# Decoder trunk of four layers: the order in which TensorE visits an expert pair, and the way dense weight slots are held and used

## The diff under test

TensorE now does all 128-column work of a pair in one stretch (`turn`, `put` of the pair before the last, `turn_pick`, both halves of `more`) between the `gate` products and the `up` products, and the `down` products of the pair before move in among the `up` products; PSUM bank 6 takes `turn_pick` and the second half of `more`. The order in which expert slots are streamed follows. A dense slot is now used for token tile 0 and at once for token tile 1 and given up after that. With that, later dense slots of a layer cycle through four raw places and three high ones, which leaves two raw places and one high place free; these, one new place of 1 MB (`spare`) and the bias place receive five expert slots while dense slots are still being loaded. The points where ScalarE and VectorE split slots, and their order of small steps in a pair, are adapted.

```diff
+def dense_places():
+
+    raws, highs = [], []
+    for layer, (first, proj, _) in enumerate(slot_starts()):
+        if layer:
+            raws += range(4)
+            highs += range(4)
+        for s in range(proj - first + 1):
+            raws.append((4, 5, 0, 1)[s] if s < 4 else (2, 3, 0, 1)[s % 4])
+            highs.append(s % 4 if s < 8 else 1 + (s - 5) % 3)
+    return [*raws, *range(4)], [*highs, *range(4)]
+
+
+RAW_OF, HIGH_OF = dense_places()
+
+
+def dense_before(n, place_of, skipped=()):
+
+    earlier = [m for m in range(n) if place_of[m] == place_of[n] and m not in skipped]
+    return earlier[-1] if earlier else None
+
+
+def split_after(n):
+
+    starts = slot_starts()
+    start = max(first for first, _, _ in starts if first <= n)
+    return n - 2 if 8 <= n - start < starts[[f for f, _, _ in starts].index(start)][1] - start else n - 3
...
-            parts = [gate[0], gate[1], down[0], gate[2], down[1], gate[3], *up]
+            parts = [*gate, *up[:2], down[0], up[2], down[1], up[3]]
...
+EARLY_FROM = 8
...
-        raw = [("raw", (n - i) % RING) for i in range(RING)]
-        high = [("high", (n - i) % HIGH) for i in range(HIGH)]
+        raw, high = [("raw", i) for i in range(RING)], [("high", i) for i in range(HIGH)]
+        tail = [("high", HIGH_OF[n - 3 + i]) for i in range(3)]
         work = [("work", i) for i in range(4)]
         early, late = {0: (work, []), 1: (work[2:], work[:2]), 2: (work[:3], work[3:])}[layer % 3]
-        ring = [("bias", 0), *early, raw[5], raw[4], high[0], raw[3], high[3], raw[2], high[2], raw[1], high[1], *late, ("norm", 0),
-                raw[0], ("x", 0)]
+        ring = [("bias", 0), ("spare", 0), raw[4], raw[5], high[0], *early, raw[3], tail[0], raw[0], tail[1], raw[1], tail[2], *late,
+                ("norm", 0), raw[2], ("x", 0)]
...
-        given_up = {high[i]: AT[p, "down", 1] for i, p in enumerate(LATER[:3])}
-        at_end = [*raw[:1:-1], raw[1], raw[0], *high[3:], *work, ("x", 0)]
+        given_up = {high[i + 1]: AT[p, "down", 1] for i, p in enumerate(LATER[:3])}
+        at_end = [*raw, high[0], *work, ("x", 0)]
...
+                     "spare": sb("expert_spare", 1, SLOT),
...
-            def load(L, n):
-                gate = starts[L][2]
-                if gate <= n < gate + RING:
-                    sp.wait_ge(experts_used, last_use(L, ("raw", n % RING)))
-                elif n >= RING:
-                    sp.wait_ge(weights_used, n - RING + 1)
-                sp.dma_start(raw[:, n % RING, :], A["slots"][n]).then_inc(slot_full[n % RING], 16)
+            def load(n):
+                at, m = RAW_OF[n], dense_before(n, RAW_OF)
+                between = [L for L in range(DEPTH) if m is not None and m < starts[L][2] <= n]
+                if between:
+                    sp.wait_ge(experts_used, last_use(between[-1], ("raw", at)))
+                elif m is not None:
+                    sp.wait_ge(weights_used, m + 1)
+                sp.dma_start(raw[:, at, :], A["slots"][n]).then_inc(slot_full[at], 16)
...
+            def load_expert(L, k):
+                p, part, i = STREAM[k]
+                wait_place(L, k)
+                sp.dma_start(expert_slot(L, k), A["experts"][L, p, ROW[part] + i]
+                             ).then_inc(expert_full[places[L][k]], 16)
+
             sp.dma_start(ident, A["const"][:, 0:P]).then_inc(s_ident, 16)
             load_x(0)
             for L in range(DEPTH):
                 n_mixer, n_proj, n_gate = starts[L]
+                n_early = 5
                 for n in range(n_mixer + (2 if L else 0), n_gate):
-                    load(L - 1 if L else 0, n)
+                    load(n)
+                    i = n - n_mixer - EARLY_FROM
+                    if 0 <= i < n_early:
+                        load_expert(L, load_order[L][i])
                     if n == 2:
                         load_x(1)
                     if n == 5:
                         sp.dma_start(const[:, P:], A["const"][:, P:]).then_inc(s_const, 16)
-                for k in load_order[L]:
-                    p, part, i = STREAM[k]
-                    wait_place(L, k)
-                    sp.dma_start(expert_slot(L, k), A["experts"][L, p, ROW[part] + i]
-                                 ).then_inc(expert_full[places[L][k]], 16)
+                for k in load_order[L][n_early:]:
...
+                    load_expert(L, k)
                 for n in range(n_gate, n_gate + (6 if L + 1 < DEPTH else 4)):
-                    load(L, n)
+                    load(n)
...
-            def project_group(L, q):
-                for t in range(T):
-                    for i in range(4):
+            def project_half(L, q, c):
+                for i in range(2 * c, 2 * c + 2):
+                    for t in range(T):
                         project_slot(L, q, t, i)
...
-            def rows_group(n, count, lhs, q, t, done):
-                for i in range(min(4, count)):
-                    rows_slot(n, count, lhs, q, t, i, done)
-
-            def last_group(L, n, count, lhs, q, first=0):
-
-                for i in range(first, 4):
-                    if i == 3 and L % 3:
-                        transpose_tile(3 * L + 1, 0)
-                    rows_slot(n, count, lhs, q, 1, i, mix_done)
-                if L % 3 == 0:
-                    transpose_tile(3 * L + 1, 0)
+            def rows_both(n, count, lhs, s):
+                for t in range(T):
+                    rows_slot(n, count, lhs, s // 4, t, s % 4, mix_done)
+
+            def last_rows(L, n, count, lhs):
+
+                for t in range(T):
+                    for i in range(1, 4):
+                        rows_slot(n, count, lhs, count // 4 - 1, t, i, mix_done)
+                transpose_tile(3 * L + 1, 0)
...
-                def more(p, half):
+                def gathered(p, half):
+
+                    return 16 * L + 4 * (p // 2 + 1) + p % 2 * 2 + half + 1
+
+                def more(p):
                     if p // 2 + 1 < NG:
-                        pe.wait_ge(place_ready, PAIRS * L + p + half)
-                        gather(p // 2 + 1, p % 2 * 2 + half, 7)
+                        if p:
+                            pe.wait_ge(xg_ready, gathered(p - 1, 0))
+                        gather(p // 2 + 1, p % 2 * 2, 7)
+                        if p:
+                            pe.wait_ge(place_ready, PAIRS * L + p + 1)
+                        gather(p // 2 + 1, p % 2 * 2 + 1, 6)
...
                 def turn_pick(p):
-                    if p // 2 + 1 < NG:
-                        pe.wait_ge(xg_ready, 16 * L + 4 * (p // 2 + 1) + p % 2 * 2 + 1)
                     pe.wait_ge(pw_ready, PAIRS * L + p + 1)
                     for t in range(T):
-                        last = nc.tensor.transpose(psum[:, 7, t * P:(t + 1) * P], pw[:, t, :], ident[:, :])
+                        last = nc.tensor.transpose(psum[:, 6, t * P:(t + 1) * P], pw[:, t, :], ident[:, :])
                     last.then_inc(place_in_psum, 1)
...
-                more(0, 0)
+                more(0)
                 for s in range(4):
                     if s == 2:
+                        pe.wait_ge(xg_ready, gathered(0, 1))
                         turn_pick(0)
-                    if s == 3:
-                        more(0, 1)
                     wide(0, "up", 5, s)
                 for p in range(1, PAIRS):
                     last_pair = p == PAIRS - 1
                     if p % 2 == 0:
                         pe.wait_ge(xg_ready, 16 * L + 4 * (p // 2 + 1))
                     pe.wait_ge(silu_ready, PAIRS * L + p)
-                    wide(p, "gate", 4, 0)
+                    for s in range(4):
+                        wide(p, "gate", 4, s)
                     turn(p - 1)
-                    wide(p, "gate", 4, 1)
+                    if p > 1:
+                        put(p - 2)
+                    else:
+                        pe.wait_ge(place_ready, PAIRS * L + p)
+                    turn_pick(p)
+                    more(p)
                     pe.wait_ge(ht_ready, PAIRS * L + p)
-                    if not last_pair:
-                        if p > 1:
-                            pe.wait_ge(y_ready, 2 * (PAIRS * L + p - 1))
-                        down(p - 1, 0, 6)
-                    wide(p, "gate", 4, 2)
-                    if not last_pair:
-                        pe.wait_ge(y_ready, 2 * (PAIRS * L + p) - 1)
-                        down(p - 1, 1, 6)
-                    wide(p, "gate", 4, 3)
-                    if not last_pair:
-                        put(p - 1)
-                        more(p, 0)
                     wide(p, "up", 5, 0)
                     wide(p, "up", 5, 1)
                     if last_pair:
-                        pe.wait_ge(place_ready, PAIRS * L + p)
-                    turn_pick(p)
-                    wide(p, "up", 5, 2)
-                    if last_pair:
-                        pe.wait_ge(y_ready, 2 * (PAIRS * L + p - 1))
```

(155 more changed lines are left out.)

86 lines of the change are left out of this document (43 added, 43 removed).

## The computation

```python
for i in range(DEPTH):                       # DEPTH = 4
    mix = (conv, retention, sgu)[i % 3](x)   # dense projections in and out
    x = _layer_norm(ALPHA * x + mix, ln_g[i, 0], ln_b[i, 0])
    ffn = _moe(x, router_w, router_b, moe_w_gate[i], moe_w_up[i], moe_w_down[i])
    x = _layer_norm(ALPHA * x + ffn, ln_g[i, 1], ln_b[i, 1])
    emb = p[i] @ ple_w_proj[i]
    gate = jax.nn.sigmoid(x @ ple_w_gate[i] + ple_b_gate[i])
    x = x + gate * emb

# _moe, with top 2 of 16 experts chosen per token; combine holds their weights
for e in range(N_EXPERTS):                   # D_EXPERT = 512
    he = jax.nn.silu(hf @ w_gate[e]) * (hf @ w_up[e])
    y = y + combine[:, e:e + 1] * (he @ w_down[e])
```

## Where the time went without the edit

| | us |
|---|---|
| median of 3 runs | 1684.28 |
| profiled execution, its own time | 1684.41 |
| span of its profile | 1682.6 |
| TensorE matmuls busy | 1638.7 (97%) |
| TensorE weight loads busy (overlaps) | 950.3 (56%) |
| VectorE busy | 693.5 (41%) |
| ScalarE busy | 460.5 (27%) |
| data moved | 534.43 MB, mean 318 GB/s |

### One profiled run, no edit

One profiled execution on the slowest core, in us unless ns is written; L12 is line 12 of the kernel. 1 busy time (PEld: TensorE's weight loads), 2 busy tenths in 40 slices (PEclk: granted clock), 3 DMA queues, 4 the chain that ended last, 5 costly groups with the idle time before them and its releaser, 6 DMA issues.

```text
span 1682.6 us, 17775 instructions
## 1 busy us (share of the span) xinstructions
PE 1638.7 (97%) x7484; PEld 950.3 (56%) x7484; DVE 693.5 (41%) x1028; ACT 460.5 (27%) x550; POOL 47.1 (3%) x48
## 2 busy tenths in 40 slices
PE   7999999999999999999999999999999999999998
PEld 6864343368777644333688777534334786443335
DVE  4571111194657621111856754411114657211117
ACT  5521111144433211111444342211112552111112
POOL 0000000110000000001010000000001000000010
PEclk9999999999999999999999999999999999999999
DMA  7499999955433899999544355999998549999992
GB/s 289 183 396 369 422 421 422 420 197 220 160 141 139 355 422 420 422 420 421 231 184 186 140 197 203 421 402 420 421 420 335 187 170 395 362 423 420 422 419 106
DMA packets 75146, 534.43 MB, mean 318 GB/s; under 512 B 8976, under 2 KB 9136, under 8 KB 10544
## 3 DMA queue, kind: packets, MB, share of 16 engines
q1 hardware_dynamic: 73728, 530.96, 77.6%
q0 software_dynamic: 1328, 2.21, 0.4%
HBM read 532.08 MB, written 1.05 MB: 317 GB/s over the span
## 4 chain that ended last, share of the span: by engine, by line
PE 84%; DVE 9%; DMA 5%; ACT 2%; issue 1%; SPq 0%; DVEq 0%; ACTq 0%
PE psum L966 37%; PE psum L580 10%; PE psum L582 10%; PE psum L581 10%; PE psum L958 4%; PE psum L976 4%; DMA raw<-in_experts 3%; PE psum L724 3%; PE psum L591 2%; DVE w_lo L1474 2%; ACT w_hi L1179 1%; DVE work_r L1474 1%; DMA raw<-in_slots 1%; PE psum L1031 1%; PE psum L855 1%
## 5 line engine op out<-in xcount | busy, mean ns | idle before, releaser
L1474 DVE TENSOR_TENSOR w_lo<-raw,w_hi 128x2048 fp32r<-128x2048 f32 x116 | 262.1, 2287 | 159.6 <-ACT w_hi L1179 155.1
L580 PE MATMUL psum<-w_hi,xT_hi 128*128 128x512 f32 x640 | 254.8, 398 | 7.4 <-DVE w_lo L1474 6.6
L582 PE MATMUL psum<-w_hi,xT_lo 128*128 128x512 f32 x640 | 249.8, 390 | 0.0
L581 PE MATMUL psum<-w_lo,xT_hi 128*128 128x512 f32 x640 | 249.6, 390 | 0.0
L1179 ACT ACTIVATE w_hi<-raw 128x2048 fp32r<-128x2048 f32 x116 | 216.7, 1909 | 57.8 <-PE psum L582 51.8
L1179 ACT ACTIVATE work<-psum 128x512 f32<-128x512 f32 x156 | 91.0, 593 | 396.5 <-PE psum L582 206.7
L966 PE MATMUL psum<-raw,xg 128*64 128x512 f32 x744 | 176.0, 597 | 0.0
L580 PEld LDWEIGHTS psum<-w_hi,xT_hi 128*128 128x128 f32 x640 | 120.6, 188 | 37.1 <-issue 7.6
L581 PEld LDWEIGHTS psum<-w_lo,xT_hi 128*128 128x128 f32 x640 | 120.7, 189 | 25.7 <-issue 1.2
L582 PEld LDWEIGHTS psum<-w_hi,xT_lo 128*128 128x128 f32 x640 | 120.4, 188 | 25.5
L1179 ACT ACTIVATE xg<-psum 128x512 f32<-128x512 f32 x72 | 42.5, 597 | 268.0 <-PE psum L958 239.0
(11 more groups left out here) (169 smaller groups left out, 1668.9 us busy)
## 6 DMA issues: line engine op xcount, KB each, us to landing
raw<-in_experts SPq DMA_DIRECT2D x144, 1024.0 KB, 15.3
raw<-in_slots SPq DMA_DIRECT2D x120, 1024.0 KB, 4.9
expert_work<-in_experts SPq DMA_DIRECT2D x100, 1024.0 KB, 16.2
expert_high<-in_experts SPq DMA_DIRECT2D x64, 1024.0 KB, 13.1
expert_bias<-in_experts SPq DMA_DIRECT2D x24, 1024.0 KB, 14.1
x<-in_experts SPq DMA_DIRECT2D x24, 1024.0 KB, 16.2
expert_norm<-in_experts SPq DMA_DIRECT2D x20, 1024.0 KB, 15.3
expert_y<-in_experts SPq DMA_DIRECT2D x4, 1024.0 KB, 16.3
```

The source lines that it names most:

```text
L580: mm(out, lhs[0], rhs[0], start=start, stop=False)
L581: mm(out, lhs[0], rhs[1], start=False, stop=False)
L582: return mm(out, lhs[1], rhs[0], start=False, stop=stop)
L1474: return tt(lo, whole, hi.bitcast(F), ALU.subtract)
```

## Expected

The prediction took TensorE and the weight stream to run neck and neck in the expert phase. It summed 1684.3 - 26.6 (fewer column-width switches) + 1 (new stalls) to about 1658.5 us, range 1641 to 1675 us.

## Timing with the edit

The edit saved 1.2% of the run time.

The changed kernel takes 1663.61 us (median of 4 runs, 1662.28 to 1664.86) against 1684.62 us for the kernel before on the same chip: ratio 0.988, 95% interval 0.9867 to 0.9892. The spans of the two profiles are 1682.6 and 1660.5 us, 22.1 us apart. The same landmarks in both traces cut them into stages: a mixer goes from the transposes of the layer's embedding input (four matmuls of `turn_p`) to the first gather of the expert phase, and an expert phase from there to the filler matmuls ahead of the gate.

What follows compares the result with a forecast made beforehand.

Steps and rivals of the forecast that it cites:

- Fewer switches between 64- and 128-column matmuls save TensorE time: Expert pairs: fewer round trips between narrow and wide matmuls save 6.65 us a layer, 26.6 us for four.
- round trip: TensorE in an expert pair: entering the narrow kind (about 0.15 us) and the wide kind (0.20 us), 0.35 us together.
- The stream would cover it: Weight stream: five expert slots loaded in the dense phase give up to 12.4 us lead a layer, covering the 6.65 us.
- The dense phase would keep its time, with 1 us of new stalls: Mixers: matmuls kept, 5.4 us feed per slot against 4.20 us splitting, three high places suffice; about 1 us net stalls.
- The way to the slower side: Mixers: ScalarE and VectorE split too late for shorter rings, 50 us added, about 1708 us; slower had chance 0.08.

Runs made afterwards that it cites:

- The regrouping by itself: Kernel before with only the changed's order of work inside an expert pair; dense use, places and load order as before: 1682.02 us against 1683.32 us, ratio 0.9993.

## Looking back

### Why the time came out where it did

The forecast was 1658.5 us, and the kernel takes 1663.6 us against 1684.6 us. That the total is close is luck: two errors cancelled. The pairs and the weight stream were to give 26.6 us and gave 8.3 us; the dense part was to cost 1 us and gave 14.2 us. Only the first step below held. (The forecast's own sum, 1684.3 - 26.6 + 1, is 1658.7 us.)

**The main cause of the gain is the new use of dense slots.** With the work inside a pair put back as before, and the dense part kept, the kernel took 1668.9 us against 1683.3 us: the dense part alone gives 14.4 of the 21.0 us.

**Fewer switches between 64- and 128-column matmuls save TensorE time: right, about a quarter too large.** The prediction put a round trip at 0.35 us and the sum at 6.65 us a layer, 26.6 us in all. A pair of layer 1 went from 26.29 to 25.47 us with three round trips less, 0.27 us each: an entry into the narrow kind cost 0.15 us as assumed, one into the wide kind 0.12 us and not 0.20 us. The traces have 32 entries into the narrow kind in an expert phase before and 13 after, 19 fewer, as counted. With half of each later expert load left out, so that the stream never binds, an expert phase took 214.2 us with the old order and 208.8 us with the new one: 5.4 us a layer, 21.6 us in all. The Trainium skill, "TensorEngine Tiling (Array Packing)", Key Properties, says that changing the tiling mode drains TensorE. The traces agree that a switch costs time: 5.4 us for 19 round trips is 0.28 us each.

**The stream would cover it: wrong, and the step that failed hardest.** The prediction counted five slots loaded in the dense phase as up to 12.4 us of lead a layer. The lead in fact grew by one slot. In the trace of before the last expert slot of layer 1 that TensorE waits for lands 196.8 us after the first gather (788.07 - 591.27), in the trace of after the same slot of the stream 193.9 us (776.27 - 582.37): 2.9 us, about one load of 2.49 us. (The 140 GB/s that it took for the dense phase is one stretch of layer 2; over the whole mixer of layer 1 the trace of before has 205 GB/s.) An expert phase starts with every place filled or on its way in both kernels (in layer 1, 19 loads issued ahead of the first gather before and 20 after), so what sets the lead is how many places there are, 19 before and 20 after, and when those last come free. The early loads make up for something that the same change takes away: with a ring of four raw places instead of six the last dense load can only go out later. SyncE's queue turned to the loads behind the dense ones, in the kernel before and in the changed one, at

```profile
546.91 0.43 SPq L478 DMA_DIRECT2D expert_bias<-in_experts  x1
```

```profile
549.74 0.91 SPq L513 DMA_DIRECT2D expert_work<-in_experts  x2
```

which is 44.4 us before the first gather there (591.27) and 32.6 us here (582.37). With the early loads moved behind the dense ones the kernel took 1696.1 us; without the one new 1 MB place, 1672.1 us. The early loads are needed to stand still, and the new place is the net gain: with it the expert phases take 851.6 us, without it 861.4 us, hardly other than before (859.9 us).

So the stream, and not TensorE, sets how long a phase is. With half of each later load left out the phases took 856.9 us in the kernel before and 835.2 us in the changed one (the layer whose first gather happened to run at the full clock counted like the others). With whole loads they take 859.9 and 851.6 us, 3.0 and 16.4 us more, of which 1.2 us of the 16.4 us is a slower clock at one gather and the rest waiting. So 13.4 of the 21.6 us that TensorE saves are lost again, and the 8.2 us left are the 8.3 us by which the expert phases shrank. The regrouping by itself, on the kernel before, changed nothing that can be measured: 1682.0 us against 1683.3 us (interval of the ratio 0.9983 to 1.0003), with 32 waits for expert slots. The Trainium skill, "DMA: Bandwidth & Descriptors", Specifications, has 435 GB/s as the ceiling of the fabric into SBUF and about 358 GB/s as the limit of HBM for one core. The traces show 420 to 422 GB/s held from HBM through each expert phase, with this core alone at work, so the first agrees and the second did not bind here, and the measurement decides. At 358 GB/s a slot would take 2.93 us, an estimate from that page.

**The dense phase would keep its time, with 1 us of new stalls: wrong.** The mixers shrank from 651.2 to 637.0 us, and they do so with the dense part alone (636.9 us). The prediction saw three high places where there had been four, and compared the mean cost of a split (4.20 us on ScalarE and VectorE together) with the mean feed of a slot (5.4 us). It did not ask when places come free, nor what else the two engines do between splits. Before, four slots were used for token tile 0 first, and none was given up for 11 us (48 matmuls, 0.23 us apart); then all four were given up 2.7 us apart, and the splits came in a burst. In the mixer of layer 1 VectorE had a rotation step of 1.22 us between two splits of 2.29 us, 3.5 us a slot, while TensorE needed the next slot 2.7 us after the last. Used slot by slot, a place comes free every 5.4 us, and there is room for both.

The waits at `w_lo` themselves are the small part. Ahead of the last product of each mixer TensorE's waits come to 12.3 us in the trace of before and 6.1 us in that of after, and only 1.6 us of the 12.3 us, in four waits, are for `w_lo` (0 of the 6.1 us). The others are for small results of the mixer, ahead of which a split of a weight slot stood in several cases in the order of ScalarE or VectorE. The chain ahead of the longest wait of layer 3, before:

```profile
1389.93 1.90 ACT w_hi L1179
1391.84 0.53 ACT work_r L1179
...
1392.38 0.70 DVE work_r L1474
```

and at the same place after, where no split stands in it:

```profile
1371.00 1.89 DVE work L1644 x3
1372.89 0.61 DVE work_r L1520
```

TensorE was idle for 1.95 us there before and for 1.30 us after, and layer 0 has the same pair of waits. The wait also cost clock: before, the granted clock was 0.57 over the next 3.9 us and matmuls started 0.43 us apart instead of 0.23 us; after, it stayed at 1.00 (third number from the end of each line, busy times by engine ahead of it):

```profile
1393.10:1397.00 3.90, 3.87 (x10) 3.05 (x11) 3.80 (x5) 2.72 (x3) 0.00 (x0) 0.57 1.00 378
```

```profile
1373.50:1377.50 4.00, 3.96 (x17) 3.23 (x18) 2.78 (x5) 2.50 (x3) 0.00 (x0) 1.00 0.30 127
```

The mixers have three such stretches before (layers 0, 2 and 3) and one after (layer 2), each worth 1.6 us. This part of the gain does not stand in every execution: with the regrouping alone, where the mixers are those of before, the mixer of layer 0 had the same wait of 1.95 us and kept a granted clock of 1.00, and it took 102.9 us instead of 104.5 us.

In each of the long mixers a further 2.3 us lie behind the last product, and they are a matter of order and not of places: VectorE split the transposed tile 0 ahead of the last tile's layer norm before, and behind it after. The waits (6.2 us, and some 1.4 us hidden in records), the clock (3.2 us) and these 4.5 us are 15.3 us, against 14.2 us measured; other stretches are the difference. No run took the parts of the dense change apart: using a slot for both tiles at once, the moved points of splitting and the later transposition of tile 0 all came together, so what each is worth alone is not shown.

**The way to the slower side** (splits too late for the shorter rings) did not set the time. In the changed mixer of layer 1 TensorE is busy without a gap. It shows at one place, in layer 2, where a split of 1.90 us on ScalarE now stands ahead of a small step and one wait grew from 1.90 to 2.84 us.

### What to carry to other kernels

Where two resources end a stage together, as TensorE and the weight stream did here, price a saving on one by the slack of the other, and count that slack in places that are free early, not in loads issued early: loads moved ahead fill the same places, and only one more place of 1 MB was worth 2.4 us a layer. For a ring between a producer and a consumer compare not mean rates but the times at which places come free, and what else the producer has to do in between: a consumer that gives up four places at a time gets splits in bursts, and here most of the loss was small steps that stood behind them. A busy share of 97% hides waits when records are longer than the distance between starts; compare starts.

### What the runs showed of the hardware that I had not expected

The record of a narrow matmul is 0.592 us long while two of them start every 0.42 to 0.43 us, so 0.17 to 0.20 us of each wait is hidden: the list of waits gave 9.4 us in 19 waits where the starts give 12.9 us. A single late slot costs more than its wait: behind 6.63 us of waiting, eight matmuls took 3.68 us instead of 1.94 us at a granted clock of 0.50, that is 1.2 instead of 2.4 GHz, and without early loads the expert phases lost 33.0 us where the trace lists 25.0 us in the four waits. The same wait does not always cost clock: behind 1.95 us of idle time in the mixer of layer 0 the granted clock was 0.55 in the trace of before and 1.00 in that of the kernel with the regrouping alone.
